# Late down product: the sums of weights made by GpSimd in place of VectorE

### What does this kernel compute?

```python
def swiglu(h, w_in, w_out):
    gate, up = jnp.split(h @ w_in, 2, axis=-1)
    return (jax.nn.silu(gate) * up) @ w_out
...
        x = x + g2 * swiglu(h2, w_ffn_in[i], w_ffn_out[i])
```

### What was edited?

GpSimd's loop over the items now treats the late pairs as it treats the up tiles: low part of A11, S1, low part of A12, S2, S3, S4, then the other low parts (for a late pair that of S2 comes after S4). For the first pair, S3 waits for the end of the up tiles (`f_h`) and for the last hidden tile's low part (`m_hl`). VectorE's `weight_sum` and its calls are gone.

```diff
             for n, item in enumerate(ITEMS):
-                if item[0] != "up":
-                    for j in range(PIECES[item[0]]):
+                if item[0] == "down":
+                    for j in range(4):
                         piece_low(item, j)
                     continue
+                late_one = item[0] == "late"
                 a11, a12, a21, a22 = raw_quarters(n)
                 s1, s2, s3, s4 = weight_sums(n)
                 s0 = sums_before(n)
@@ -1073,10 +1074,18 @@
                     pool.wait_ge(c_lo, late(c_lo, ALL_SUMS))
                 elif n == 2:
                     pool.wait_ge(f_used, late(f_used, PIECE0["down", 0] + 4))
+                elif n == N_LAST + 1:
+                    pool.wait_ge(f_h, late(f_h, 2 * FAST))
+                    pool.wait_ge(m_hl, upto(4))
                 gp.tensor_tensor(s3, a11, a21, ALU.subtract).then_inc(f_s, 1)
-                piece_low(item, PC_S2)
-                split(item, PC_S2)
+                if late_one:
+                    pool.wait_ge(f_s, late(f_s, s0 + 2))
+                else:
+                    piece_low(item, PC_S2)
+                    split(item, PC_S2)
                 gp.tensor_tensor(s4, a12, s2, ALU.subtract).then_inc(f_s, 1)
+                if late_one:
+                    piece_low(item, PC_S2)
                 for j in (PC_S1, PC_S3, PC_S4, PC_A22):
                     piece_low(item, j)
...
-            def weight_sum(n, which):
...
-                sums = {5: (1, 2), 6: (3, 4)} if n % M_PAIRS == 0 and n > 0 else {1: (1,), 2: (2,), 3: (3,), 4: (4,)}
...
-                    if n + 1 < SPANS * M_PAIRS:
-                        for which in sums.get(j, ()):
-                            weight_sum(N_LAST + 1 + n + 1, which)
...
-                        if i > 0 and m == 5:
-                            for which in (1, 2, 3, 4):
-                                weight_sum(N_LAST + 1, which)
```

### What did one profiled run look like?

The page is one execution under the profiler, slowest core; times in us unless marked ns, Lnnn a source line. Parts: engine busy times, 40 slices in busy tenths (PEclk is TensorE's granted clock), DMA queues, the critical chain, the costliest instruction groups (busy, mean ns, idle before and its releaser), DMA issues.

```text
span 2813.3 us, 60969 instructions
## 1 busy us (share of the span) xinstructions
PE 2744.0 (98%) x25491; PEld 2289.8 (81%) x25491; DVE 1631.2 (58%) x1807; ACT 955.9 (34%) x1447; POOL 944.7 (34%) x691
## 2 busy tenths in 40 slices
PE   5999999999999999999999999999999999999999
PEld 4797989798989898988787777788887788888887
DVE  4645454545454545469694667466648543333896
ACT  5312121212121212135455768301113333333443
POOL 0403030303030303034343111233333477777443
PEclk9999999999999999999999999999999999999999
DMA  5202020202020202033332111356511133234353
GB/s 210 75 21 60 22 60 21 61 21 61 21 61 21 61 21 61 11 116 115 122 110 71 37 58 50 123 192 216 170 57 53 45 113 108 83 105 141 125 168 94
DMA packets 255360, 235.00 MB, mean 84 GB/s; under 512 B 24354, under 2 KB 213884, under 8 KB 255100
## 3 DMA queue, kind: packets, MB, share of 16 engines
q1 hardware_dynamic: 241632, 183.74, 21.6%
q10 hardware_dynamic: 13467, 47.31, 4.7%
HBM read 184.08 MB, written 46.92 MB: 82 GB/s over the span
## 4 chain that ended last, share of the span: by engine, by line
PE 92%; DVE 3%; ACT 2%; issue 1%; DMA 0%; SPq 0%; POOL 0%; ACTq 0%; DVEq 0%; POOLq 0%
PE ps L306 68%; PE ps L1241 3%; PE ps L1255 3%; PE ps L1252 2%; PE ps L1219 2%; PE ps L1304 1%; PE ps L1441 1%; PE ps L1466 1%; PE ps L1209 1%; PE ps L1454 1%; PE ps L1175 1%; PE ps L1288 1%; PE ps L1261 1%; PE ps L1307 1%; PE ps L1157 1%
## 5 line engine op out<-in xcount | busy, mean ns | idle before, releaser
L306 PE MATMUL ps<-x_hi,w_hi 128*128 128x512 f32 (+1 forms) x2372 | 801.5, 398 | 6.4 <-DVE x_lo L2854 2.4
L306 PE MATMUL ps<-x_lo,w_hi 128*128 128x512 f32 (+1 forms) x2372 | 783.1, 390 | 0.0
L306 PE MATMUL ps<-x_hi,w_lo 128*128 128x512 f32 (+1 forms) x2372 | 783.1, 390 | 0.0
L296 POOL CAST w_hi<-w_raw 128x1024 fp32r<-128x1024 f32 (+2 forms) x161 | 154.0, 957 | 1545.4 <-PE ps L306 1290.7
L306 PEld LDWEIGHTS ps<-x_hi,w_hi 128*128 128x128 f32 (+1 forms) x2372 | 436.9, 187 | 114.8 <-issue 21.7
L306 PEld LDWEIGHTS ps<-x_hi,w_lo 128*128 128x128 f32 (+1 forms) x2372 | 444.0, 187 | 96.7
L306 PEld LDWEIGHTS ps<-x_lo,w_hi 128*128 128x128 f32 (+1 forms) x2372 | 444.2, 187 | 92.7
L298 POOL TENSOR_TENSOR w_lo<-w_raw,w_hi 128x1024 fp32r<-128x1024 f32 (+2 forms) x161 | 330.1, 2050 | 12.9
L306 PE MATMUL ps<-x_sums,w_hi 128*128 128x512 f32 x648 | 201.8, 392 | 0.6 <-issue 0.6
L1052 POOL TENSOR_TENSOR w_lo<-arena,w_hi 128x384 fp32r<-128x384 f32 (+1 forms) x124 | 155.7, 1256 | 109.4 <-ACT w_hi L2211 109.4
L2514 DVE COPY_PREDICATED arena<-hid,ps 128x256 f32<-128x256 int32 x144 | 71.9, 499 | 141.7 <-PE ps L1252 90.0
(11 more groups left out here) (346 smaller groups left out, 4374.5 us busy)
## 6 DMA issues: line engine op xcount, KB each, us to landing
w_raw<-in_w_in SPq DMA_DIRECT2D x78, 512.0 KB, 4.0
arena<-in_w_ada SPq DMA_DIRECT2D x48, 512.0 KB, 6.1
arena<-gates_sig ACTq DMA_DIRECT2D x40, 512.0 KB, 4.3
w_raw<-in_w_ffn_in SPq DMA_DIRECT2D x26, 512.0 KB, 4.2
gates_sig<-arena ACTq DMA_DIRECT2D x24, 512.0 KB, 2.7
under<-in_w_ffn_in SPq DMA_DIRECT2D x18, 512.0 KB, 5.8
hidden_sums<-arena SPq DMA_DIRECT2D x36, 256.0 KB, 2.6
under<-hidden_sums SPq DMA_DIRECT2D x11, 768.0 KB, 6.5
```

Of the source, the lines that this page charges most:

```text
L296: nc.gpsimd.tensor_copy(hi, raw).then_inc(s_whi, 1)
L306: ins = nc.tensor.matmul(dst[h], wp, xp[h], start=first and m == 0, stop=last and m == 2, skip_group_check=on)
```

### What were the times without the change?

| | |
|---|---|
| median of 3 runs | 2814.61 us (2813.52 to 2817.66) |
| the profiled execution: its time, its span | 2815.15 us, 2813.3 us |
| late down product in the trace | about 2628 to 2808 us |
| busy from 2640 to 2660 us: PE, DVE, ACT, POOL | 20.00, 14.70, 7.59, 10.23 us |
| busy from 2680 to 2700 us: PE, DVE, ACT, POOL | 19.40, 19.52, 9.09, 8.46 us |
| busy from 2700 to 2720 us: PE, DVE, ACT, POOL | 20.00, 17.64, 8.36, 11.03 us |
| busy from 2400 to 2590 us (up tiles): PE, DVE, POOL | 190.00, 71.99, 145.14 us |
| granted TensorE clock from 2590 us on | 1.00 |

### What happened to the run time?

New time over old: 1.0028, so close to no change.

| | before | after |
|---|---|---|
| median of 8 runs each | 2817.05 us (2813.52 to 2820.54) | 2823.69 us (2820.36 to 2827.77) |
| ratio to before | | 1.0028, 95% interval [1.0018, 1.0037] |
| span of the profiled execution | 2813.3 us | 2821.8 us |

A forecast was written before the change was run, and what follows sets the result against it. The prediction took TensorE to bound the late down product; contention of +2.5 us less 0.5 us of VectorE's relief gave +2.0 us, so 2816.6 us, range 2813.0 to 2821.0 us.

The forecast's parts named there:

- What bounds the stretch: Late down product: TensorE is the bound, so taking work off VectorE can win back 1.2 us at most, under 0.05%.
- GpSimd has room for the work: Each late pair: 11 GpSimd instructions of 1.02 us, 11.2 us, fit into about 14.3 us that TensorE needs.
- The prediction's rival: VectorE's low parts delay GpSimd, S2 late in every pair: 12 pairs lose 0.7 us each, 2825 us; slower by over 0.2%: 0.13.
- The contention: Pairs five and nine: GpSimd's sums stretch VectorE's low parts, 1.0 to 1.5 us each, plus 0.5 us before the addition at 2620.
- 0.5 us ahead of the first pair: Ahead of the addition at 2620: the sums now meet VectorE's low parts there, costing 0.5 us.
- two or three waits: Pairs five and nine: two or three further waits of half a GpSimd instruction for each pair, 1.0 to 1.5 us each pair.
- twelve thirds: Pairs five and nine: twelve VectorE low parts of a third precede products that TensorE is about to start.
- 1.03 us per third: VectorE's low parts, before the change: stretched to a mean of 1.03 us, seemingly beginning only after the GpSimd instruction beside them ended.
- The relief of VectorE: Late down product: VectorE, freed of the 48 sums, returns perhaps 0.5 us.

### Why was the prediction wrong?

**The main cause of the measured loss.** The kernel went from 2817.05 to 2823.69 us, 6.6 us, mainly because GpSimd's instructions, now with the sums among them, ran at the same time as VectorE's last low parts of the next hidden operand, in the fifth and the ninth of the twelve pairs. VectorE makes each such low part in three instructions, one for each third of the operand. In those two pairs TensorE starts a product as soon as the last third is split, so any delay of these thirds is TensorE's idle time. Two thirds took 2.24 us beside GpSimd's instructions and 1.45 us without; two such delays in a row turned breaks of 0.33 and 0.36 us into 1.93 us each.

Four further kernels show it, timed beside the kernel before at a median of 2815.81 us. "Set" means the four sums of one pair; the sets of the sixth and tenth pair are those made in the fifth and ninth. With only these two sets on GpSimd the kernel took 4.4 us more than before; with only these two back on VectorE 2.2 us more; with all sums on GpSimd but these two sets behind the thirds 2.0 us more; with the first pair's set given back as well as those two 1.0 us less, a ratio of 0.9998 [0.9989, 1.0007]. So the time at which the instructions run decides, not which engine makes the sums.

**What bounds the stretch: right.** TensorE was said to be the bound of the late down product, with 1.2 us at most to be won. The kernel with nine of twelve sets on GpSimd is as fast as before within the noise and no faster.

**GpSimd has room for the work: right.** Eleven instructions of 1.02 us were said to fit into the time that TensorE needs for a pair, about 14.3 us; in the trace before it needs 14.6 us, a little more. Over 39.00 us between the two pairs in question GpSimd was busy for 32.24 us and TensorE for 38.99 us. The prediction's rival, low parts of S2 late in every pair at 0.7 us each, does not show: the four pairs between the two breaks took 0.5 us more than before, not 2.8 us. That rival named a time, 2825 us, that lies close to the measured one by luck, as its reason did not come about.

**The contention: right in kind and place, too small in size.** This is the step that failed first. The prediction put further waits into the fifth and ninth pair at 1.0 to 1.5 us each and carried the lower end into its sum, and 0.5 us ahead of the first pair. The breaks of the two pairs grew by 1.8 us (0.45 + 1.93 against 0.26 + 0.33) and 1.6 us; ahead of the first pair the low part grew from 1.66 to 2.44 us, 0.8 us. The count of "two or three waits" of half a GpSimd instruction was the weak point: in each pair four thirds stood beside an instruction of GpSimd each, and their delays of 0.4 us added up to the growth of 1.6 us, none hidden by another. Two readings under it were off as well: the prediction spoke of twelve thirds in these pairs, where the kernel's table has nine in each, and its 1.03 us per third was read from one row of the trace before, while another there has 0.72 us. The Trainium skill, "SBUF — State Buffer", section "Who interferes with whom", says that a VectorE instruction with two SBUF inputs contends with a GpSimd instruction that reads SBUF, and that one with at most one SBUF input, outside the 2-port modes, does not. The trace agrees on both: the thirds and sums stretch (1.45 to 2.24 us for two thirds, 1.02 to about 1.45 us for one sum), while the additions, one of whose two large inputs comes from PSUM, stay at 0.74 us. By that rule every third beside a GpSimd instruction counts.

**A term that was not in the sum: the clock.** The prediction added up waits as if TensorE went on at full speed after each. Behind one of the two long breaks TensorE ran at its lower clock level for about 3.5 us, and nine products took 3.86 us instead of 2.31 us, 1.55 us more. This followed the break of the ninth pair in the changed kernel and that of the fifth in the kernel with two sets on GpSimd; in the kernel before and in the three others without breaks of this length the granted clock was 1.00 at both places. Why it followed one break of this length and not the other stays open.

**The relief of VectorE: wrong.** It was credited with 0.5 us. No row shows a gain: the additions' waiting for TensorE grew from 31.7 to 80.0 us in this stretch, so the free time lay where VectorE was early already.

Together: the forecast was +2.5 - 0.5 = +2.0 us; the traces show +3.4 us in the breaks of two pairs, +0.8 us ahead of the first, +1.55 us by the clock and no relief, 5.7 us in all. A rest of 0.8 us goes with the sums of the other pairs and was not taken apart. The range reached to 2821.0 us and left the clock and the full row of thirds out. Of the 7.1 us between the forecast of 2816.6 us and the measured time, 2.4 us are the base: the prediction started from three runs of before with a median of 2814.61 us, and eight gave 2817.05 us.

### What carries over to other kernels?

Before an instruction with two SBUF inputs is moved from VectorE to GpSimd, look at what VectorE runs at the new time, not at how full either engine is: what matters is whether TensorE waits for a VectorE instruction that reads two SBUF operands beside it. If it does, the same work can stay on GpSimd behind that instruction, by a wait on a semaphore that is there already; here that left 2.0 us of a loss of 6.6 us. And a break of TensorE of about two microseconds is to be priced with the slow products that can follow it.

### What did the runs show of the hardware that was not expected?

- Both engines slowed down beside each other, not only one of them: from 2697.6 to 2702.7 us in the changed kernel GpSimd's instructions took about 1.45 us in place of 1.02 us, and VectorE's thirds about 1.12 us each in place of 0.72 us.
- A break of 1.93 to 1.95 us was followed by about 3.5 us at the lower clock in two of four cases, although TensorE had been dense before it. What decides between them was not tried.
